# Reordering ScalarE's copies and casts at the start of a Strassen-like FFN, and TensorE's small products in the mLSTM phase

## The edit

Three things are reordered; no operation is added or left out. On ScalarE in each FFN, plain_silu(3) is issued ahead of high31(0); the copies v and p5 of unit 0 move behind hidden_high(3) and the casts h11 and h12 of unit 1; and unit 1 goes through the loop that the later units use, so its copy of v comes behind the casts h11, h12 and h31 of unit 2. On VectorE, low31(0) is issued ahead of low_x(6). On TensorE in the mLSTM phase, the eight sample maxima are taken in two groups instead of four, the sample log weights lie between slices 1 and 2, and inter_weights follows keys_by_token directly in all four rounds.

```diff
@@ VectorE, FFN
         take_gate(6)
+        low31(0)
         low_x(6)
-        low31(0)
         low_x(5)
@@ ScalarE, FFN
         high_x(4)
+        plain_silu(3)
         high31(0)
-        plain_silu(3)
         high22(0)
         copy_a1(0)
-        copy_v(0)
         hidden_high(3)
-        copy_p5(0)
         high11(1)
         high12(1)
+        copy_v(0)
+        copy_p5(0)
         copy_u3(0)
         high24(1)
         high31(1)
         copy_a1(1)
-        copy_v(1)
         silu_upper(0)
-        silu_lower(0)
-        high22(1)
-        copy_p5(1)
-        hidden_high(PLAIN)
-        copy_u3(1)
-        high11(2)
-        high12(2)
-        high31(2)
-        high24(2)
-        silu_upper(1)

         for n, (a, b) in enumerate(SEGMENTS):
             u0, u1, q0 = max(a, PLAIN) - PLAIN, b - PLAIN, 2 * PLAIN + DC * n
-            for u in range(max(u0, 2), u1):
+            for u in range(max(u0, 1), u1):
                 more = u + 1 < u1
                 if u > u0:
                     silu_lower(u - 1)
                 high22(u)
-                copy_a1(u)
+                if u > 1:
+                    copy_a1(u)
                 if u > u0:
                     hidden_high(PLAIN + u - 1)
                 if more:
@@ TensorE, mLSTM
                 pe.wait_ge(S["ct"], 1)
-                sample_maxima(range(2))
+                sample_maxima(range(4))
                 panel(p, 0, 1)
-                sample_maxima(range(2, 4))
+                sample_maxima(range(4, MH)).then_inc(S["b4"], 1)
                 panel(p, 1, 2)
-                sample_maxima(range(4, 6))
+                sample_log_weights()
                 panel(p, 2, 3)
-                sample_maxima(range(6, MH)).then_inc(S["b4"], 1)
-                panel(p, 3, 4)
-                sample_log_weights()
             keys_by_token(j)
-            panel(p, 4, 5)
             inter_weights(j)
+            panel(p, 4 if j else 3, 5)
             log_weights(a)
```

## What the kernel has to compute

```python
def swiglu(h, wg, wu, wd):
    return (jax.nn.silu(h @ wg) * (h @ wu)) @ wd

def mlstm_chunk(carry, inp):
    c, n, m = carry
    q, k, v, ig, lf = inp
    b = lax.cumsum(lf, axis=2)
    dmat = jnp.where(causal, b[..., :, None] - b[..., None, :] + ig[..., None, :], -jnp.inf)
    inter = b + m[..., None]
    m_row = jnp.maximum(inter, jnp.max(dmat, axis=-1))
    w_intra = jnp.exp(dmat - m_row[..., None])
    w_inter = jnp.exp(inter - m_row)
    qk = jnp.einsum('bhtd,bhsd->bhts', q, k) * w_intra
    num = w_inter[..., None] * jnp.einsum('bhtd,bhdv->bhtv', q, c) + jnp.einsum('bhts,bhsv->bhtv', qk, v)
    ...
```

## The kernel as it stood

| | before |
|---|---|
| median of 3 runs | 1297.88 us (1296.65 to 1298.69) |
| the profiled execution's own time | 1296.65 us |
| its span in the profile | 1294.8 us |
| TensorE matmul busy | 1252.6 us, 97% |
| VectorE busy | 885.6 us, 68% |
| ScalarE busy | 583.3 us, 45% |
| GpSimd busy | 149.8 us, 12% |
| mean granted TensorE clock | 0.99 |

### Its profile

How to read it: one execution, slowest core, us unless ns; L and a number is a source line. 1 busy time by engine, 2 the same in 40 slices (tenths; PEclk the granted TensorE clock), 3 DMA queues, 4 the chain that set the end, 5 groups by cost and what they waited for, 6 DMA issues and landing times. The chain is left out here.

```text
span 1294.8 us, 23950 instructions
## 1 busy us (share of the span) xinstructions
PE 1252.6 (97%) x9754; PEld 1203.5 (93%) x9754; DVE 885.6 (68%) x1362; ACT 583.3 (45%) x1050; POOL 149.8 (12%) x154
## 2 busy tenths in 40 slices
PE   7997989999999999999999999999999999999998
PEld 6986757999999999999999999999999999999998
DVE  5899674779847874786864444386798478747853
ACT  6432453245524653464434345642355246534542
POOL 3970000510000000002500000015100000000000
PEclk9999999999999999999999999999999999999999
DMA  7457010332232324232342122124523323242323
GB/s 186 118 72 148 18 56 1 99 115 81 81 116 77 104 74 122 82 99 68 86 131 66 52 68 64 56 66 115 147 71 91 112 77 104 76 126 82 98 69 100
DMA packets 235365, 115.69 MB, mean 89 GB/s; under 512 B 35124, under 2 KB 233224, under 8 KB 235224
## 3 DMA queue, kind: packets, MB, share of 16 engines
q1 hardware_dynamic: 232840, 113.46, 31.9%
q10 hardware_dynamic: 2416, 0.70, 0.4%
HBM read 107.77 MB, written 7.38 MB: 89 GB/s over the span
## 5 line engine op out<-in xcount | busy, mean ns | idle before, releaser
L2193 PE MATMUL ps<-ff_xh,ff_h 128*128 128x272 f32 x720 | 208.3, 289 | 3.6 <-ACT ff_a L2593 2.8
L2194 PE MATMUL ps<-ff_xl,ff_h 128*128 128x272 f32 x720 | 208.7, 290 | 0.0
L2195 PE MATMUL ps<-ff_xh,ff_l 128*128 128x272 f32 x720 | 207.7, 288 | 0.0
L2193 PEld LDWEIGHTS ps<-ff_xh,ff_h 128*128 128x128 f32 x720 | 135.7, 188 | 5.3 <-issue 3.9
L2195 PEld LDWEIGHTS ps<-ff_xh,ff_l 128*128 128x128 f32 x720 | 135.6, 188 | 0.0
L2194 PEld LDWEIGHTS ps<-ff_xl,ff_h 128*128 128x128 f32 x720 | 135.2, 188 | 0.0
L2090 DVE TENSOR_TENSOR wlo<-wraw,whi 128x1024 fp32r<-128x1024 f32 (+1 forms) x60 | 74.0, 1233 | 26.6 <-ACT whi L2085 26.2
L3006 PE MATMUL ps<-xh,whi 128*128 128x272 f32 x400 | 87.1, 299 | 0.0
L2085 ACT CAST whi<-wraw 128x1024 fp32r<-128x1024 f32 (+1 forms) x60 | 59.9, 998 | 60.0 <-PE ps L2195 59.4
L2193 PE MATMUL ps<-ff_xh,ff_tails 128*128 128x272 f32 x288 | 83.2, 289 | 0.0
L2194 PE MATMUL ps<-ff_xl,ff_tails 128*128 128x272 f32 x288 | 83.1, 289 | 0.0
(11 more groups left out here) (629 smaller groups left out, 3524.8 us busy)
## 6 DMA issues: line engine op xcount, KB each, us to landing
ff_raw<-in_w_up SPq DMA_DIRECT2D x72, 256.0 KB, 3.3
ff_raw<-in_w_gate SPq DMA_DIRECT2D x72, 256.0 KB, 4.2
wraw<-in_w_down SPq DMA_DIRECT2D x64, 256.0 KB, 3.0
wraw<-in_w_in_odd SPq DMA_DIRECT2D x48, 256.0 KB, 3.0
wraw<-in_w_down SPq DMA_DIRECT2D x32, 192.0 KB, 2.6
wraw<-in_w_in_even SPq DMA_DIRECT2D x20, 256.0 KB, 4.6
wraw<-in_w_gate SPq DMA_DIRECT2D x16, 256.0 KB, 3.1
wraw<-in_w_up SPq DMA_DIRECT2D x16, 256.0 KB, 3.1
```

The costliest lines, as they stand in the source:

```text
L2193: pe.matmul(out, hi, xh, start=first, stop=False, skip_group_check=onto)
L2194: pe.matmul(out, hi, xl, start=False, stop=False, skip_group_check=onto)
L2195: return pe.matmul(out, lo, xh, start=False, stop=last, skip_group_check=onto)
```

## A guess before measuring

TensorE was taken to set the pace where the change acts. 1297.9 + 2.5 + 3.1 (the FFNs) - 0.95 (mLSTM) = 1302.5 us; predicted 1302.3 us, range 1298.8 to 1305.0.

## Measured

The edit cost 1.2% of the run time.

| | before | changed |
|---|---|---|
| median of 4 runs | 1297.27 us (1296.05 to 1298.69) | 1312.72 us (1309.62 to 1313.92) |
| ratio to before | | 1.0116, 95% interval 1.0098 to 1.0135 |
| span of the profiled execution | 1294.8 us | 1311.6 us |
| its mean granted TensorE clock | 0.99 | 0.983 |

The account below looks back on a forecast made before the run.

Parts of the forecast that it names:

- The FFN term: Both FFNs: TensorE's stalls for copies of v, less present waits swallowed; 2.5 us net in the first, 3.1 in the second.
- The first: First FFN, unit 0: copy_v(0) behind both casts of unit 1, copied only by 321.6, so TensorE stalls about 2.7 us.
- The second stall: First FFN, unit 1: copy_v(1) behind the hidden cast and three more, near 334.5, needed about 332.3; some 2.5 us.
- The mLSTM term: mLSTM phase, TensorE: five round trips between plain and rounded fp32 work go, about 0.19 us each, saving 0.95 us.
- The waits that the delay was to swallow: FFNs, start of units: TensorE's present waits for ScalarE's copies, 1.41 us for a1 of unit 2 and smaller, offset the stalls.

## Looking back

### Why the prediction was wrong

The changed kernel took 1312.7 us where 1302.3 was forecast (the terms add up to 1302.5), in a range up to 1305.0. The direction was right; of the sum, the terms of the two FFNs were right in size, that of the mLSTM phase had the wrong sign, and the largest, what TensorE's lower clock costs, was missing.

**The main cause is TensorE's granted clock.** In the trace of the changed kernel the clock is 0.50 (1.2 GHz) for about 17 us in the mLSTM phase, from 677 to 694 us, with the engine busy throughout, and for 3.4 us more in each of two other places, near 845 us and behind the second FFN's long wait. The stage with the long stretch grew from 145.8 to 154.5 us; in a run of the same TensorE order at full clock it took 146.8, so the stretch costs 7.7 us. The stage behind grew by 1.5 us, and the second FFN's by 1.3 more than in kernels without the low stretch. Together that is 10.5 of the 16.8 us by which the profiled spans differ. All runs taken together say the same: span times mean clock, an estimate of the time at full clock, is 1288.9 us in the mean in six runs of the changed kernel and 1282.4 in 57 of the kernel before, so 6.5 us of the 15 remain at full clock and 8.6 are the clock's. The prediction worked with durations at full clock alone, and held no term for the clock: that is the step that failed. The Trainium skill's page "TensorE: Matmul & The Clock Gate", section "What's actually happening", says that the clock passes either half or all of its pulses and that activity releases the throttle. The windows agree on the two levels: 0.50 and 1.00, with values between only where a window holds both. The second half is not borne out as plainly: the clock fell in the midst of windows in which the profile shows TensorE busy throughout.

**What brings the low clock is open.** The low clock is no property of the new order alone: the kernel before had it too, in one of 57 runs as low as 0.983 (1304.3 us). With the FFN changes alone and the mLSTM phase's order put back, the kernel took 1304.4 us (ratio 1.0051), and in its trace the mLSTM stages were as long as before, 145.8 and 152.6 us; but one of its ten runs took 1312.0 us at 0.980. With only the first unit of each FFN reordered, the trace shows 6.8 us at half clock near 831 us, in the mLSTM phase with its old order. With the new order of the small products low clocks are more frequent: none of the three traces with the old order has a low stretch among the first small products of the phase, and seven of the eight traces with all or part of the new one do, 3.4 to 17 us long. With that order alone the runs went from 1296.3 us at a mean clock of 0.992 to 1308.3 at 0.982; with the whole change all six had 0.981 to 0.985. Grouping the maxima or moving inter_weights, each with the FFN change, gave 1.0085 and 1.0069 against 1.0116 for both. A later start of the phase changed nothing that shows beyond its own 2.3 us, and packing the small products still closer gave only 1.0018. So what in the order decides remains open. By the ratios the FFN part (6.6 us) and the mLSTM part (4.2) make 10.8 us together, the whole 15. By the estimate from spans and clocks the two parts add up at full clock, 5.7 and 1.2 against 6.5 us (each part against before on its own chip), while their losses to the clock, 2.0 and 3.4 us with errors of about 1.4 each, stand against 8.6. So the gap lies mostly in the clock, and it is too near those errors to say that the two parts together do more than each by itself.

**The FFN term was right in net size, in part by luck.** Forecast were 2.5 and 3.1 us for the two FFNs, from copies of v (the partial sum after a unit's third product) that stand behind casts in ScalarE's order while TensorE's seventh product waits for them. In the trace of the changed kernel the first FFN's stage grew by 2.2 us; the second's grew by 3.0 in the two traces that have the same FFN order and no low clock there. At full clock the FFN changes alone cost 5.7 us by the estimate from spans and clocks, and 5.6 was forecast. ScalarE's timeline in the first FFN of the changed kernel shows both stalls in the making, and TensorE's the waits:

```profile
318.13 0.65 ACT L2626 CAST hx_a<-ff_up 128x544 fp32r<-128x544 f32 x1 [3.75 <-DVE ff_up L2414]
318.68 0.61 ACT L2555 CAST ff_h<-ff_raw 128x512 fp32r<-128x512 f32 x1
319.20 0.61 ACT L2561 CAST ff_tails<-ff_raw 128x512 fp32r<-128x512 f32 x1
319.72 0.38 ACT L2599 COPY ff_v<-ps 128x272 f32<-128x272 f32 x1
...
330.98 0.65 ACT L2626 CAST hx_b<-ff_up 128x544 fp32r<-128x544 f32 x1 [0.89 <-DVE ff_up L2382]
331.53 0.61 ACT L2555 CAST ff_h<-ff_raw 128x512 fp32r<-128x512 f32 x1
332.05 0.61 ACT L2561 CAST ff_tails<-ff_raw 128x512 fp32r<-128x512 f32 x1
332.57 1.04 ACT L2575 CAST ff_h<-ff_s 128x1024 fp32r<-128x1024 f32 x1
333.51 0.38 ACT L2599 COPY ff_v<-ps 128x272 f32<-128x272 f32 x1
```
```profile
320.15 0.40 PE L2193 MATMUL ps<-ff_xh,ff_h 128*128 128x272 f32 x1 [1.66 <-ACT ff_v L2599]
...
333.94 0.40 PE L2193 MATMUL ps<-ff_xh,ff_h 128*128 128x272 f32 x1 [2.95 <-ACT ff_v L2599]
```

The two stalls inside it were off in opposite directions. The first was put at 2.7 us, from weights that landed at 320.2 us before, and measured 1.66: the first weight cast now starts at 318.68, and what holds it is the hidden cast ahead of it, which waits 3.75 us for VectorE's product. That product is itself 1.0 us later than before (317.37 instead of 316.34), because VectorE's low31(0) waits 1.66 us for the cast that now stands behind SiLU. The second stall was put at 2.5 and measured 2.95. The two make 4.6 us where 5.2 was forecast; in the first FFN the old waits that they took up were 2.0 us, where the forecast's net of 2.5 leaves 2.7. So smaller stalls and smaller waits set each other off in the net. The copy of v, which before ran 3.0 us behind the copy of a1, runs 5.7 us behind it here (313.99 to 319.72), with ScalarE idle for most of that time. The Trainium skill's page on the clock gate, section "Architectural detail: the array is 16× 32×32, not 1× 128×128", says that ScalarE's queue is strictly first in, first out; this timeline agrees.

**The mLSTM term had the wrong sign.** Forecast was 0.95 us saved, 0.19 for each of five round trips between plain and rounded fp32 products that go. In a run without low clock the stage became 1.0 us longer. The count was right and the price was not. Moving inter_weights costs 0.38 us in each of four rounds (2.86 us instead of 2.48 from the keys' transposes to the second log product), although it saves a round trip: the keys and inter_weights are plain fp32, the slices and the log products rounded, so of three changes of type in a round (keys to slice, slice to inter_weights, inter_weights to log weights) one is left (inter_weights to slice). One price for every change of type does not fit these rows. The wide product of inter_weights holds the engine for 1.05 us ahead of a slice and for 0.86 ahead of the log weights, and it starts 0.53 us behind the keys' transposes, where a slice starts after 0.36. Four times 0.38 is 1.5 us; the rest, 0.5 to 0.6 us saved, is the grouped maxima's: in the first round the time from the first of the maxima to the last log product of the first head fell from 9.66 to 9.48 us although it holds one 0.38.

**The waits that the delay was to swallow.** Before, TensorE waited 1.4 us in each FFN for the copy of the third unit's first partial sum (a1), and the stalls were to take these waits up. With the whole change they are gone. But with only the first unit reordered they were not taken up: the kernel became 3 us slower (ratio 1.0023), and 1.35 us of the wait stayed, since ScalarE's chain waits for TensorE in the second unit and shifts with it.

### What to carry to other kernels

On an engine that issues in program order, a copy that the bottleneck waits for must not stand behind an instruction that itself waits for something else; the price is read from when that instruction could start at the earliest, and the whole loop through the other engines moves with it. What a sum at full clock can hold was less than half of the cost here (6.5 of 15 us). Where TensorE's stream contains small products or the change creates waits of some microseconds, read the granted clock by windows, and judge by several runs, since one profile may have caught a run without the low clock. When small products are moved, look which neighbours they lose as well as which they gain; here fewer changes of type took longer.

### What the runs showed of the hardware that I had not expected

TensorE's granted clock fell to half while the engine was busy in every window, for about 17 us in the changed kernel (677 to 694 us), for 6.8 and 3.4 us in kernels with half of the mLSTM change, and for 6.8 us near 831 us in a kernel with the phase's old order. What ran ahead of it, at 1.00, were slices of large matmuls mixed with small products: 8 contracted rows and 32 columns in the first case, 32 and 64 rows in the last. Behind a wait of 2.9 us with TensorE idle the clock fell too, for 3.4 us, behind four of the eight such waits in the four traces with the whole FFN part; one costs about 1.4 us. The kernel with the new mLSTM order alone ran at mean clocks from 0.982 to 0.992 in ten runs, 12 us apart in time, and the kernel before at 0.983 to 0.993 in 57, 10.5 us apart.
